# Attention maxima of the heads of depth 64, computed two by two on the two halves of TensorE's rows

## The diff under test

The maxima of A heads stay as they are. Those of B and C heads are issued in pairs: in the step of an even `j` both products of `j` and `j + 1`, in banks 0 and 1, one on rows 0 to 63 and the other on rows 64 to 127. Both now use high parts alone. For the upper rows GpSimd copies the high part of keys 512 to 1279 into a new buffer, `k_far`, for each new key head. In B heads the two products with the identity follow the pair. VectorE takes the maxima in the steps in which it took them before.

```diff
+    c.k_far = [take(f"k_far{i}", [P, T - 512], F32R) for i in range(2)]
...
+    def pe_work(h, i):
+        work = []
+        for what, head, j in side_work(h, i):
+            if what != "max" or kind(head) == "A":
+                work.append((what, head, j))
+            elif j % 2 == 0:
+                work += [("max", head, j), ("max", head, j + 1)]
+        return work
...
-                    r = 96 if kind(h) == "A" else P
-                    out = bank(c, b, w)
-                    keys = c.k1[kv(h)][0:r, k0:k0 + w]
...
-                    mm = pe.matmul(out, c.q1[h % 3][0:r, qt * P:qt * P + P], keys, start=True, stop=kind(h) != "B")
...
+                def max_pair(h, j, banks):
+                    n = kv_count(h)
+                    pe.wait_ge(q_hi, 3 * h + MAXES[j + 1][0] // 4 + 1)
+                    pe.wait_ge(k_hi_low, 3 * (n - 5) + MAXES[j + 1][3] + 1)
+                    pe.wait_ge(far_copied, 2 * (n - 5) + MAXES[j + 1][3])
                     if kind(h) == "B":
                         pe.wait_ge(table_hi, 2 * (h - 3))
+                    for half in range(2):
+                        qt, k0, w, kb = MAXES[j + half]
+                        rows = slice(64 * half, 64 * half + 64)
+                        keys = c.k2[kv(h)][rows, k0:k0 + w] if half == 0 else c.k_far[kv(h)][rows, k0 - 512:k0 - 512 + w]
+                        if kind(h) == "B":
+                            keys = keys[:, ::-1]
+                        mm = pe.matmul(bank(c, banks[half], w), c.q1[h % 3][rows, qt * P:qt * P + P], keys, start=True, stop=kind(h) != "B")
+                        if kind(h) != "B":
+                            mm.then_inc(max_scored, 1)
+                    if kind(h) == "B":
+                        for half in range(2):
+                            qt, k0, w, kb = MAXES[j + half]
+                            x0 = 1024 + qt * P - k0 - w
+                            pe.matmul(bank(c, banks[half], w), c.ident_r[:], c.gh[h % 2][:, x0:x0 + w], start=False, stop=True).then_inc(max_scored, 1)
...
+                def far_k(h, b):
+                    t0, w = BLOCKS[b]
+                    n = 2 * (kv_count(h) - 5) + b
+                    pool.wait_ge(k_raw, 32 * (kv_count(h) - 1))
+                    pool.wait_ge(scored, NS * (h - 1))
+                    settle((64, P), far_copied, n)
+                    pool.tensor_copy(c.k_far[kv(h)][64:P, t0 - 512:t0 - 512 + w], c.rk[64:P, t0:t0 + w]).then_inc(far_copied, 1)
...
+                    if i in (1, 2) and new_kv(h + 1) and h + 1 >= 4:
+                        far_k(h + 1, i)
```

More of the change, by code:

```diff
@@ L1150, in side_work @@
         return work
-    side_order = [item for g in range(G_TOTAL) for item in side_work(*divmod(g, NS))]
+    def pe_work(h, i):
[6 more added lines that the diff above has]
+        return work
+    side_order = [item for g in range(G_TOTAL) for item in pe_work(*divmod(g, NS))]
     side_bank = {item: SIDE + n % 2 for n, item in enumerate(side_order)}
@@ L1172, in attention @@
         table_raw, k_hi_low, table_hi, table_lo = sem("table_raw"), sem("k_hi_low"), sem("table_hi"), sem("table_lo")
+        far_copied = sem("far_copied")
         weights = sem("weights")
@@ L1282, in max_scores @@
                     pe.wait_ge(q_hi, 3 * h + qt // 4 + 1)
[L1283 to L1286, removed]
+                    pe.wait_ge(k_hi, 3 * (kv_count(h) - 1) + kb + 1)
+                    pe.matmul(bank(c, b, w), c.q1[h % 3][0:96, qt * P:qt * P + P], c.k1[kv(h)][0:96, k0:k0 + w],
+                              start=True, stop=True).then_inc(max_scored, 1)
@@ L1292, in max_scores @@
-                    if kind(h) == "B":
-                        keys = keys[:, ::-1]
-                    mm = pe.matmul(out, c.q1[h % 3][0:r, qt * P:qt * P + P], keys, start=True, stop=kind(h) != "B")
[L1295 to L1298, removed]
+                    for half in range(2):
[7 more added lines that the diff above has]
+                            mm.then_inc(max_scored, 1)
@@ L1321, in _ @@
                         scores(g)
-                    for item in side_work(*divmod(g, NS)):
+                    for item in pe_work(*divmod(g, NS)):
                         if n >= 2:
@@ L1325, in _ @@
                         what, h, j = item
-                        if what == "max":
+                        if what == "max" and kind(h) == "A":
                             max_scores(h, j, side_bank[item])
+                        elif what == "max":
+                            if j % 2 == 1:
+                                max_pair(h, j - 1, (side_bank["max", h, j - 1], side_bank[item]))
                         elif what == "values":
@@ L1541, in _ @@
                         scale_output(o)
-        end_phase(nc, [c.latents_stored, c.heads_stored, q_raw, k_raw, v_raw, table_raw, consts, q_hi, k_hi, k_hi_low, q_lo, k_lo, table_hi, table_lo, v_turned, v_hi,
+        end_phase(nc, [c.latents_stored, c.heads_stored, q_raw, k_raw, v_raw, table_raw, consts, q_hi, k_hi, k_hi_low, far_copied, q_lo, k_lo, table_hi, table_lo, v_turned, v_hi,
                        v_lo, max_scored, max_taken, max_ready, row_turned, row_copied, scored, exp_done, p_low, m_padded,
```

## What the kernel has to compute

```python
logits = jnp.einsum('bqhgd,bkhd->bhgqk', qblk, k).astype(jnp.float32) * scale
p = jax.nn.softmax(logits, axis=-1)
return jnp.einsum('bhgqk,bkhd->bqhgd', p.astype(v.dtype), v)
...
logits = jnp.where(mask[:, None], logits, -jnp.inf)     # B: three window patterns with a bias
m = jnp.max(logits, axis=-1, keepdims=True)
e = jnp.exp(logits - m)
```

## The kernel as it stood

| | |
|---|---|
| median of 3 runs | 3770.79 us (3768.0 to 3770.8) |
| the profiled execution | 3768.39 us, span 3766.6 us |
| mean granted TensorE clock of it | 0.987 |
| TensorE busy, products | 3660.8 us (97%), 18327 |
| weight loads busy | 3020.0 us (80%), 18327 |
| VectorE, ScalarE, GpSimd busy | 1843.0, 1568.9, 1141.5 us |

### Its profile

The page is one execution under the profiler, slowest core; times in us unless marked ns, Lnnn a source line. Parts: engine busy times, 40 slices in busy tenths (PEclk is TensorE's granted clock), DMA queues, the critical chain, the costliest instruction groups (busy, mean ns, idle before and its releaser), DMA issues. The chain is left out here.

```text
span 3766.6 us, 49891 instructions
## 1 busy us (share of the span) xinstructions
PE 3660.8 (97%) x18327; PEld 3020.0 (80%) x18327; DVE 1843.0 (49%) x2914; ACT 1568.9 (42%) x2531; POOL 1141.5 (30%) x827
## 2 busy tenths in 40 slices
PE   8999999989999999999989999999899999999998
PEld 7777777768788888888767877777787888888886
DVE  4133878954543333434541357689464333434335
ACT  4334877974312212221342357789642222221213
POOL 1233453433412122121342244434343122121123
PEclk9999999999999999999999999999999999999999
DMA  5412221113111111111323222211231111111113
GB/s 165 126 56 81 72 64 25 39 40 119 55 34 35 44 39 39 33 41 37 112 66 121 70 77 76 55 32 33 68 101 36 43 39 39 33 41 37 33 45 112
DMA packets 203404, 227.43 MB, mean 60 GB/s; under 512 B 14688, under 2 KB 163206, under 8 KB 203207
## 3 DMA queue, kind: packets, MB, share of 16 engines
q1 hardware_dynamic: 203247, 225.37, 20.0%
HBM read 173.86 MB, written 51.48 MB: 60 GB/s over the span
## 5 line engine op out<-in xcount | busy, mean ns | idle before, releaser
L220 PE MATMUL ps<-hh,wh 128*128 128x512 f32 (+1 forms) x2688 | 970.0, 361 | 26.7 <-PEq L214 17.1
L221 PE MATMUL ps<-hl,wh 128*128 128x512 f32 (+1 forms) x2688 | 955.8, 356 | 0.0
L222 PE MATMUL ps<-hh,wl 128*128 128x512 f32 (+1 forms) x2688 | 954.8, 355 | 0.0
L2447 POOL TENSOR_TENSOR wl<-raw,wh 128x1024 fp32r<-128x1024 f32 x126 | 301.7, 2401 | 1267.2 <-ACT wh L2280 1267.2
L220 PEld LDWEIGHTS ps<-hh,wh 128*128 128x128 f32 x2688 | 510.9, 190 | 105.4 <-issue 23.5
L221 PEld LDWEIGHTS ps<-hl,wh 128*128 128x128 f32 x2688 | 511.0, 190 | 76.8 <-issue 5.7
L2508 DVE SCALAR_TENSOR_TENSOR cb<-ps,params,cb 128x1023 f32<-128x1023 f32 (+1 forms) x172 | 143.9, 878 | 870.4 <-ACT cb L2289 870.4
L222 PEld LDWEIGHTS ps<-hh,wl 128*128 128x128 f32 x2688 | 510.0, 190 | 72.5
L1538 DVE TENSOR_TENSOR pl<-ps,ph 128x512 fp32r<-128x512 f32 (+1 forms) x576 | 375.2, 652 | 55.0 <-ACT ps L1383 54.6
L1492 DVE TENSOR_REDUCE mx<-ps 128x1 f32<-128x512 f32 x480 | 330.6, 689 | 141.7 <-PE ps L1297 82.8
L1382 ACT ACTIVATE ph<-ps 128x512 fp32r<-128x512 f32 (+1 forms) x576 | 329.7, 572 | 158.4 <-PE ps L1263 153.3
(11 more groups left out here) (254 smaller groups left out, 5684.2 us busy)
## 6 DMA issues: line engine op xcount, KB each, us to landing
raw<-in_w_up SPq DMA_DIRECT2D x88, 512.0 KB, 3.9
heads<-stage SPq DMA_DIRECT2D x38, 640.0 KB, 3.5
raw<-in_w_down SPq DMA_DIRECT2D x44, 512.0 KB, 3.7
rq<-heads SPq DMA_DIRECT2D x56, 320.0 KB, 4.8
raw<-in_w_in SPq DMA_DIRECT2D x32, 512.0 KB, 5.0
rk<-heads SPq DMA_DIRECT2D x32, 320.0 KB, 4.7
raw<-in_w_out SPq DMA_DIRECT2D x16, 512.0 KB, 4.3
residual<-my SPq DMA_DIRECT2D x32, 256.0 KB, 2.1
```

Source lines behind the costliest of these rows:

```text
L220: pe.matmul(out, wh, xh, start=(k == 0), stop=False)
L221: pe.matmul(out, wh, xl, start=False, stop=False)
L222: last = pe.matmul(out, wl, xh, start=False, stop=(k == len(pairs) - 1))
L2447: pool.tensor_tensor(c.wl[slot][:], c.raw[parity][:], c.wh[slot][:].bitcast(F32), ALU.subtract).then_inc(w_lo, units)
```

## Expected

The prediction took TensorE to bound the heads of depth 64; 216 pairs each losing 0.16 us, after the 0.24 us slot saved, added 35 us to the kernel before, giving 3806 us, range 3784 to 3842 us.

## Timing with the edit

Run time went up by 1.8%.

| | before | after |
|---|---|---|
| median | 3770.8 us | 3838.8 us (3837.4 to 3839.9) |
| ratio, 95% interval | | 1.0182 (1.0164 to 1.02) |
| mean granted TensorE clock of the profiled execution | 0.987 | 0.985 |

The account below looks back on a forecast made before the run.

Parts of the forecast that it names:

- TensorE sets the pace, so what its stream loses moves the end: Heads of depth 64: TensorE is busy 189.87 of 190 us, so every nanosecond added or taken moves the end.
- A pair saves one slot of TensorE, if its products overlap: Products for maxima on TensorE: two running at once on their halves of the rows save 0.24 us at full width.
- The way to 64 rows and back costs more than the slot saves, 0.16 us per pair, 35 us in all: TensorE, 216 pairs: switching costs exceed the 0.24 us saved, a net loss of 0.16 us each, 35 us.
- the way in: TensorE going from products on all rows to products on 64 rows: about 0.09 us per pair.
- the bare load on the way back: TensorE returning to all rows: a weight load that no product hides, about 0.10 us per pair.
- The second load: TensorE, weight load of a pair's second product: some 0.10 us that nothing hides.
- emptying the array: TensorE returning from 64 rows to all rows: about 0.10 us per pair for the array to empty.
- Nothing else is added: Whole kernel: 216 pairs times 0.16 us, 35 us, is the full loss, with no term for waits for banks.
- GpSimd's extra copies fit in: GpSimd, heads of depth 64: busy 83 us of a 190 us stretch, so the extra copies of keys fit in.
- pairs that don't overlap: TensorE: if a pair's products don't overlap at all, the loss is nearer 0.3 us per pair, 3836 us.

## Afterwards

### Why the prediction was right in its direction and lacked a term

The main cause of the 68 us is that issuing the products for maxima in pairs makes TensorE wait for banks that are not yet empty, and that the switch to 64 rows and back costs more than the slot which a pair saves. With the pairs kept, but every product on all 128 rows, the kernel took 3811.0 us against 3769.3 us, 41.7 us more for the pairing alone. Of these, 24.5 us went away when ScalarE copied the rows of maxima out of their banks one exponential sooner. With the pairs on halves of the rows instead of all of them the time was 26.3 us longer in the form of the change, and 31.4 us longer with the earlier copy; this is net of the saved slot.

- *TensorE sets the pace, so what its stream loses moves the end.* Right. Nothing else absorbed the loss: a C head took 25.0 us before and 27.6 us after, from the start of its scores to those of the next head, and 66.2 of the 69.5 us by which the span grew lie in the attention of the two layers.
- *A pair saves one slot of TensorE, if its products overlap.* They do, 0.01 us apart. The Trainium skill, "TensorEngine Tiling (Array Packing)", section "Tiling Modes", says that tiles can run loads and products in parallel; the trace agrees, with both loads started inside 0.01 us and 0.43 us until the next load for a pair where a single product on 64 rows held TensorE for 0.42 us.
- *The way to 64 rows and back costs more than the slot saves, 0.16 us per pair, 35 us in all.* Right in mechanism and near in size: going from pairs on 128 rows to pairs on halves cost 31.4 us with the earlier copy, 0.145 us for each of 216 pairs, and 26.3 us, 0.12 us each, in the form of the change. Of its pieces, the way in (0.09 us) and the bare load on the way back (0.10 us) came out as read from the transposes. The second load was put at 0.10 us and cost 0.01 us; emptying the array was put at 0.10 us, and what the pair holds beyond one slot is 0.43 - 0.23 = 0.20 us. The two errors cancel, so the nearness of the sum is in part luck. The Trainium skill, "TensorEngine Tiling (Array Packing)", section "Tiling Modes", also says that a change of the tiling mode drains TensorE; the trace agrees in so far as the weight load of a pair starts only with its product, after 0.36 us in which no weights were loaded, where loads otherwise hide under the product before. With single products on 64 rows in the order of the kernel before, 432 such ways cost 159.3 us, 0.37 us each.
- *Nothing else is added.* This is the step that failed: the sum, 35 us, had the price of the rows as its only term, and the waits of the pair for banks were put at nothing without a reason. Both products must have their banks before the first may start, so the pair waits for the item right before it, while a single product waited for the one two places before. Behind a row of maxima that item is ScalarE's copy, issued after two exponentials of 0.6 us each. The pair then started 0.86 or 1.20 us after its scores and not 0.55 us. Putting the copy between the two exponentials took 19.4 us off the change and 24.5 us off the pairs on 128 rows: this wait is shown. One pair per C head still waited for the copy even then, started 0.72 us behind its scores, and so the wait is worth somewhat more.
- *GpSimd's extra copies fit in.* Right as far as the trace shows: ahead of the pairs of the change it puts no idle time of TensorE down to GpSimd. With pairs on 128 rows and the earlier copy it puts 1.5 us there, for the low part of the keys, which the pairs of the change don't use.

What stays open is the 17.2 us that pairs on 128 rows with the earlier copy still cost. By the traces 8.0 us of it lie in the last B head of each layer, where the maxima of the first C head are made and rows and values wait for banks of a pair that VectorE has not yet read. About 3.6 us are what is left of the wait for the row's copy. The rest is spread over the other heads of depth 64 and was not followed. No run removed these, and GpSimd's extra copies stayed in that kernel too, so what they add is not shown.

The sum gave 3806 us, 33 us too little. The range, 3784 to 3842 us, held the measured 3838.8 us because it allowed for pairs that don't overlap, 3836 us. That was not what happened; the waits, which the sum left out, filled the place. That the range held was luck.

### What to carry to other kernels

Two products on halves of the rows run in the time of one, but the way there and back costs more than one slot here: a pair alone lost 0.17 us by the trace. An estimate from the same figures is that two pairs in a row, with one way there and back and a second slot of 0.23 us saved, would gain some 0.06 us; no run here shows it. When items with a ring of two banks are issued in pairs, the wait moves from the item two places before to the item just before; look for the slowest engine that empties a bank, and for what it does first. That a copy of 0.58 us stood behind two exponentials and not between them cost 19.4 to 24.5 us, about half of what the saved slots were to bring (an estimate of 47 us, from 192 slots of 0.23 us and 24 of 0.12 us).

### What the runs showed of the hardware

A single product on 64 rows between products on 128 rows cost 0.37 us more than one on 128 rows, measured over 432 of them, so a smaller product was a dearer one. The loads and products of a pair in two banks started within 0.01 us of each other, where I had expected the second load to take 0.10 us of its own.
